# First gate and up pass of a streaming encoder layer, its cells reordered to the order in which inputs arrive

### What is the reference?

```python
def half_swiglu(x, g, w_in, w_out):
    h = rmsnorm(x, g)
    gate, up = jnp.split(h @ w_in, 2, axis=-1)
    return x + 0.5 * ((jax.nn.silu(gate) * up) @ w_out)

def layer(x, hist, p):
    x = half_swiglu(x, norm_ffn1, ffn1_w_in, ffn1_w_out)     # the change is in this one
    h = rmsnorm(x, norm_mix)
    u, q, k, v, ga, gb = jnp.split(h @ w_in, SPLITS, axis=-1)
    ...
    x = x + (g_a * (ya @ w_pool_proj) + g_b * (yb @ w_attn_proj)) @ w_out
    x = half_swiglu(x, norm_ffn2, ffn2_w_in, ffn2_w_out)
    return x, new_pool, new_k, new_v
```

### What does the change do?

The 25 cells of the first quarter of the first feed-forward run in the order of a list `FIRST`: (0,0) alone, then blocks 0 to 2 on groups 0 and 1 by turns, blocks 0 to 2 on group 2, block 3 on groups 0 to 2, and so on, groups 3 and 4 brought in later. Four tables say after which cell (by its place in the list) the squares, statistics, roots and scaled tiles of the coming group stand on their engines. TensorE waits for each scaled tile by itself where it waited for the last of the group. Group 0 is loaded in four pieces and alone by SyncE; GpSimd waits for its second piece, then loads weight blocks and the other x groups in one list on its own queue.

```diff
--- before.py
+++ after.py
@@ -78,14 +78,32 @@
+FIRST = [(0, 0), (0, 1), (1, 0), (1, 1), (2, 0), (2, 1), (0, 2), (1, 2), (2, 2), (3, 0), (3, 1), (3, 2),
+         (0, 3), (1, 3), (2, 3), (3, 3), (4, 0), (4, 1), (4, 2), (4, 3), (0, 4), (1, 4), (2, 4), (3, 4), (4, 4)]
+FIRST_LOADS = ["w0", "x1", "w1", "w2", "x2", "w3", "x3", "w4", "x4", "w5", "w6"]
+
+SQUARES = {0: [(1, range(8))], 4: [(2, range(4))], 5: [(2, range(4, 8))], 8: [(3, range(4))], 9: [(3, range(4, 8))],
+           15: [(4, range(4))], 16: [(4, range(4, 8))]}
+STATS = {0: [(1, range(8))], 5: [(2, range(8))], 9: [(3, range(4))], 10: [(3, range(4, 8))],
+         16: [(4, range(4))], 17: [(4, range(4, 8))]}
+ROOTS = {0: 1, 5: 2, 10: 3, 17: 4}
+NORMED = {0: [(1, range(8))], 5: [(2, range(8))], 10: [(3, range(4))], 11: [(3, range(4, 8))],
+          18: [(4, range(4))], 19: [(4, range(4, 8))]}
+
+
+def pieces(g):
+    return 4 if g < 2 else 2
+
+
 def ffn_steps(f):
 
 
     for qi, js in enumerate(QUARTERS):
         head = js[:HEAD[f]] if qi == 0 else []
-        for g in range(NG):
-            for j in head:
-                yield "gu", qi, j, g
+        for j, g in FIRST if (f, qi) == (1, 0) else [(j, g) for g in range(NG) for j in head]:
+            yield "gu", qi, j, g
         for j in js[len(head):]:
             for g in range(NG):
                 yield "gu", qi, j, g
@@ -286,7 +304,7 @@
     KP = signal("sample_keys")
 
     COL = signal("colv_in", 16)
-    XIN = [[signal("x_in%d%d" % (g, hf), 16) for hf in range(2)] for g in range(NG)]
+    XIN = [[signal("x_in%d%d" % (g, hf), 16) for hf in range(pieces(g))] for g in range(NG)]
     RING = [signal("ring%d" % i, 16) for i in range(NSLOT)]
     WO = [signal("wo%d" % i, 16) for i in range(2)]
     IDN = signal("ident_in", 16)
@@ -363,7 +381,6 @@
                     j, g = a, b
                     i = blk0 + j
                     n = ns[g]
-                    pe.wait_ge(HN, norm, g, KC - 1)
                     pe.wait_ge(RING[i % NSLOT], "w", i)
                     w = wblk(i)
                     for half in range(2):
@@ -371,12 +388,14 @@
                             pe.wait_ge(*ffn_empties[f, kind, qi, a, b, half])
                         bk = ffn_bank[f, kind, qi, a, b, half]
                         for kc in range(KC):
+                            pe.wait_ge(HN, norm, g, kc)
                             mm = T.matmul(ps[:, bk, 0:n], lhsT=w[:, kc, 128 * half:128 * half + 128],
                                           rhs=hT[:, kc, c0s[g]:c0s[g] + n], start=(kc == 0), stop=(kc == KC - 1))
                         mm.then_inc(*GU(f, j, g, half))
-                    if f == 1 and qi == 0 and g + 1 < NG and j in (1, 2):
-                        for kc in range(4 * j - 4, 4 * j):
-                            stat(1, g + 1, kc)
+                    if f == 1 and qi == 0:
+                        for x, kcs in STATS.get(FIRST.index((j, g)), []):
+                            for kc in kcs:
+                                stat(1, x, kc)
                     if f == 2 and qi == 0 and j == 0 and g == 0:
                         for kc in (6, 7):
                             stat(3, NG - 1, kc)
@@ -610,7 +629,7 @@
             lo, n = (LOC[g], MN[g]) if k == 3 else (0, GW)
             t = sqx[kc] if k == 1 else sqt[kc % NSQ]
             if k == 1:
-                act.wait_ge(XIN[g][kc // 4], "x")
+                act.wait_ge(XIN[g][kc * pieces(g) // KC], "x")
                 if g:
                     act.wait_ge(ST, 1, g - 1, kc)
             else:
@@ -649,12 +668,13 @@
                     S.activation(out=slt[i % 3][:, 0:n], in_=ps[:, ffn_bank[f, kind, qi, a, b, 0], 0:n],
                                  func=AF.Silu).then_inc(*SI(f, j, g))
                     i += 1
-                    if f == 1 and qi == 0 and g + 1 < NG:
-                        if j < 2:
-                            for kc in range(4 * j, 4 * j + 4):
-                                square(1, g + 1, kc)
-                        elif j == 2:
-                            rstd(1, g + 1)
+                    if f == 1 and qi == 0:
+                        at_ = FIRST.index((j, g))
+                        for x, kcs in SQUARES.get(at_, []):
+                            for kc in kcs:
+                                square(1, x, kc)
+                        if at_ in ROOTS:
+                            rstd(1, ROOTS[at_])
                 elif f == 1 and qi == 3:
                     square(2, a, b)
                     if b == 1 and a:
@@ -759,7 +779,7 @@
             lo, n, gcol = (LOC[g], MN[g], C_G3) if k == 3 else (0, GW, C_G1 if k == 1 else C_G2)
             dve.wait_ge(RS, k, g)
             if k == 1:
-                dve.wait_ge(XIN[g][kc // 4], "x")
+                dve.wait_ge(XIN[g][kc * pieces(g) // KC], "x")
             V.scalar_tensor_tensor(
                 out=hT[:, kc, C0[g] + lo:C0[g] + lo + n], in0=X[g][:, kc, lo:lo + n],
                 scalar=cv_[:, gcol + kc:gcol + kc + 1], in1=rst[norm_at[k, g] % 2][:, 0:n], op0=ALU.mult,
@@ -778,9 +798,10 @@
                                     in0=ps[:, ffn_bank[f, kind, qi, a, b, 1], 0:n], in1=slt[i % 3][:, 0:n],
                                     op=ALU.mult).then_inc(*MU(f, j, g))
                     i += 1
-                    if f == 1 and qi == 0 and g + 1 < NG and j in (3, 4):
-                        for kc in range(4 * j - 12, 4 * j - 8):
-                            normed(1, g + 1, kc)
+                    if f == 1 and qi == 0:
+                        for x, kcs in NORMED.get(FIRST.index((j, g)), []):
+                            for kc in kcs:
+                                normed(1, x, kc)
                     if f == 2 and i <= 5:
                         for x in (28 + 2 * i, 29 + 2 * i):
                             normed(3, x // 8, x % 8)
@@ -1004,8 +1025,17 @@
                 if f == 1 and qi == 0:
                     load_wo(1, 1)
 
-        for i in range(NSLOT):
-            load(i)
+        def load_x(g):
+            n = KC // pieces(g)
+            for x in range(pieces(g)):
+                G.dma_start(out=X[g][:, n * x:n * x + n, :], in_=xin[:, g, n * x:n * x + n, :]).then_inc(*XIN[g][x]("x"))
+
+        pool.wait_ge(XIN[0][1], "x")
+        for x in FIRST_LOADS:
+            if x[0] == "w":
+                load(int(x[1]))
+            else:
+                load_x(int(x[1]))
         G.dma_start(out=cb[:, 2, :], in_=ident).then_inc(*IDN("ident"))
         G.dma_start(out=Wpw[:], in_=pw).then_inc(*PWI("pw"))
         ffn(1)
@@ -1111,9 +1141,9 @@
         Q, sp = nc.sync, Engine(nc.sync)
 
         Q.dma_start(out=cv_[:], in_=colv).then_inc(*COL("colv"))
-        for g in range(NG):
-            for hf in range(2):
-                Q.dma_start(out=X[g][:, 4 * hf:4 * hf + 4, :], in_=xin[:, g, 4 * hf:4 * hf + 4, :]).then_inc(*XIN[g][hf]("x"))
+        for x in range(4):
+            Q.dma_start(out=X[0][:, 2 * x:2 * x + 2, :], in_=xin[:, 0, 2 * x:2 * x + 2, :]).then_inc(*XIN[0][x]("x"))
+        sp.wait_ge(XIN[NG - 1][1], "x")
         Q.dma_start(out=o_kc_s, in_=ck).then_inc(*OUT("kc"))
         Q.dma_start(out=o_vc_s, in_=cv).then_inc(*OUT("vc"))
         for g in range(NG):
```

### What did one profiled run look like?

How to read it: one execution, slowest core, us unless ns; L and a number is a source line. 1 busy time by engine, 2 the same in 40 slices (tenths; PEclk the granted TensorE clock), 3 DMA queues, 4 the chain that set the end, 5 groups by cost and what they waited for, 6 DMA issues and landing times.

```text
span 1513.3 us, 23147 instructions; the slowest of 8 cores (1510.5 to 1513.3 us)
## 1 busy us (share of the span) xinstructions
PE 1439.8 (95%) x8317; PEld 788.5 (52%) x8317; DVE 626.2 (41%) x1191; ACT 388.3 (26%) x638; POOL 129.2 (9%) x202
## 2 busy tenths in 40 slices
PE   4788999999999988996999999999999999999999
PEld 1344555555555545553777555545555555555554
DVE  1324523522532276554666444465253252243225
ACT  3341011011011255664555222243101101100110
POOL 1001000000000006734000000000000000000000
PEclk9889999999999999998999999999999999999999
DMA  9706051051002232206111452205512304100005
GB/s 214 173 0 89 17 81 32 1 82 31 15 15 40 43 164 80 35 15 93 26 29 29 118 147 42 51 27 79 89 28 38 61 15 63 35 15 1 1 22 209
DMA packets 43727, 88.81 MB, mean 59 GB/s; under 512 B 25472, under 2 KB 27072, under 8 KB 42336
## 3 DMA queue, kind: packets, MB, share of 16 engines
q0 software_dynamic: 16464, 48.14, 19.9%
q1 hardware_dynamic: 27152, 39.18, 8.0%
HBM read 114.97 MB, written 18.38 MB: 88 GB/s over the span
## 4 chain that ended last, share of the span: by engine, by line
PE 92%; DVE 3%; ACT 2%; issue 2%; DMA 1%; POOL 0%; DVEq 0%; ACTq 0%; SPq 0%; POOLq 0%
PE ps L374 42%; PE ps L393 21%; PE ps L455 5%; PE ps L547 4%; PE ps L575 4%; PE ps L581 4%; PE ps L598 3%; DVE hT L763 2%; PE ps L558 2%; PE ps L356 1%; PE ps L516 1%; PE ps L480 1%; DMA X<-xin 1%; ACT rstd L635 1%; PE ps L442 1%
## 5 line engine op out<-in xcount | busy, mean ns | idle before, releaser
L374 PE MATMUL ps<-hT,ring 128*128 128x448 bf16 (+1 forms) x3520 | 662.0, 351 | 26.8 <-DVE hT L763 25.9
L374 PEld LDWEIGHTS ps<-hT,ring 128*128 128x128 bf16 x3520 | 347.1, 99 | 339.4 <-issue 43.5
L777 DVE TENSOR_TENSOR Abuf<-ps,sl 128x448 bf16<-128x448 f32 (+1 forms) x220 | 134.4, 611 | 528.0 <-PE ps L374 508.6
L393 PE MATMUL ps<-Abuf,Wo 128*128 128x448 bf16 (+1 forms) x1760 | 330.9, 347 | 0.0
L649 ACT ACTIVATE sl<-ps 128x448 bf16<-128x448 f32 (+1 forms) x220 | 117.3, 534 | 754.2 <-PE ps L374 753.9
L393 PEld LDWEIGHTS ps<-Abuf,Wo 128*128 128x128 bf16 x1760 | 172.2, 98 | 150.7
L796 DVE SCALAR_TENSOR_TENSOR X<-ps,X 128x448 f32<-128x448 f32 (+1 forms) x320 | 195.6, 611 | 118.4 <-PE ps L393 115.3
L982 POOL DMA_DIRECT2D ring<-wst x71 | 38.2, 541 | 1089.7 <-PE ps L374 767.2
L455 PE MATMUL ps<-hT,ring 128*128 128x448 bf16 (+2 forms) x480 | 93.8, 346 | 0.0
L763 DVE SCALAR_TENSOR_TENSOR hT<-X,colv,rstd 128x448 bf16<-128x448 f32 (+1 forms) x120 | 76.5, 669 | 26.0 <-ACT rstd L637 26.0
L455 PEld LDWEIGHTS ps<-hT,ring 128*128 128x128 bf16 x480 | 47.4, 99 | 38.7
(11 more groups left out here) (95 smaller groups left out, 782.2 us busy)
## 6 DMA issues: line engine op xcount, KB each, us to landing
ring<-wst POOLq DMA_DIRECT2D x63, 512.0 KB, 5.8
Wo<-wo POOLq DMA_DIRECT2D x12, 768.0 KB, 14.6
X<-xin SPq DMA_DIRECT2D x10, 896.0 KB, 31.2
xsp<-X SPq DMA_DIRECT2D x5, 1792.0 KB, 5.8
X<-xsp SPq DMA_DIRECT2D x5, 1792.0 KB, 18.8
y_out<-X SPq DMA_DIRECT2D x6, 896.0 KB, 3.6
ring<-wst POOLq DMA_DIRECT2D x8, 384.0 KB, 7.2
Wo<-wo POOLq DMA_DIRECT2D x4, 512.0 KB, 19.1
```

Of the source, the lines that this page charges most:

```text
L374: mm = T.matmul(ps[:, bk, 0:n], lhsT=w[:, kc, 128 * half:128 * half + 128], rhs=hT[:, kc, c0s[g]:c0s[g] + n], start=(kc == 0), stop=(kc == ...
L393: mm = T.matmul(ps[:, bk, 0:n], lhsT=Wo[qi % 2][:, jj, 128 * m:128 * m + 128], rhs=Abuf[:, jj, c0s[g]:c0s[g] + n], start=(jj == 0), stop=( ...
L777: V.tensor_tensor(out=Abuf[:, j - QUARTERS[qi][0], c0s[g]:c0s[g] + n], in0=ps[:, ffn_bank[f, kind, qi, a, b, 1], 0:n], in1=slt[i % 3][:, 0:n],
```

### How fast was the old version?

| what | us |
|---|---|
| three runs of the kernel before | 1687.8, 1515.09, 1802.6 (median 1687.8) |
| profiled execution, its own time | 1514.32 |
| its span, slowest core (all: 1510.5 to 1513.3) | 1513.3 |
| TensorE busy in the span | 1439.8 (95%) |
| VectorE / ScalarE / GpSimd busy | 626.2 / 388.3 / 129.2 |
| mean granted TensorE clock of the cores | 0.985 to 0.986 |

### What was predicted before the run?

TensorE was taken as starved in the first pass and as the bound behind it. 15.7 + 82 + 2.7 + 11.8 + 8.6 + 3.7 + 1.6 = 126 us against 138.7 turned 1515 into 1502 us, range 1494 to 1511.

### Faster or slower?

About level: a run takes 0.35% less time than it did.

| | before | after |
|---|---|---|
| median of 8 runs | 1515.14 us | 1509.91 us |
| ratio, 95% interval | | 0.9965 (0.9953 to 0.9978) |
| span, slowest core of the profiled execution | 1513.3 us | 1509.3 us |
| spans of all cores | 1510.5 to 1513.3 us | 1505.0 to 1509.3 us |
| end of the first pass (first out-projection matmul) | 138.74 us | 133.74 us |

The kernel is 5.2 us faster, 0.35%. The forecast was 13 us; 1509.91 us lies in the range given, but the gain is well under half of what was forecast. Three of these sixteen executions were disturbed ones (1687.8 and 1802.6 us before, 1795.04 us after), and the ratio leaves them out.

What follows compares the result with a forecast made beforehand.

Steps and rivals of the forecast that it cites:

- first cell starts: First pass, group 0 loaded nearly alone: TensorE starts on its first scaled tile near 15.7 us, 10 us earlier.
- pace of the first cell: Cell (0,0) runs at VectorE's pace, 0.6 us a tile, and ends near 21.4 us; 2.7 us in the sum.
- lost at group 1: Squares behind the first silu, then statistics, function load, Ln, Exp: cell (0,1) starts only near 30.5 us; 11.8 us lost.
- lost at group 2: Four squares, the root and all tiles stand behind cell (2,1), right ahead of their use; about 8.6 us lost.
- lost at group 3: Group 3 of the first pass comes ahead of need; 3.7 us lost.
- lost at group 4: Group 4 of the first pass comes ahead of need; 1.6 us lost.
- starvation of TensorE: TensorE starves in the first feed-forward's first quarter and bounds the kernel behind it; gains there should reach the end.
- Groups 3 and 4 come ahead of need: 3.7 and 1.6 us lost: In the first pass, groups 3 and 4 come ahead of need, losing only 3.7 and 1.6 us.
- The rival named: x1 on GpSimd's queue lands near 45 us, not 21; cell (0,1) some 21 us later, about 1523 us; no chance given.

### Why the kernel gained 5 us and not 13

The main cause: the gain comes from the waits per scaled tile, and the places that the new order of cells gives the norms eat most of it. In the kernel before, with these waits alone, the time was 1499.96 us, 15 us faster. The whole change takes 1509.91. The norms of groups 3 and 4 moved two to three cells earlier in the changed kernel gave 1498.95 us: the late places at groups 3 and 4 alone cost 11 us.

The forecast named a gain from the start of the cells and a loss at each group. A cell is one weight block times one group of tokens, 16 matmuls, 3.03 us at the full rate; a group's cells read the eight scaled tiles that end its norm, and that norm stands between the cells of the groups ahead. The prediction summed an end of the first pass at 126 us; it was 133.7. Point by point, from the slowest core's trace (stretches less 3.03 us a cell and 0.19 us a statistics matmul):

| term | forecast | measured |
|---|---|---|
| first cell starts | 15.7 | 18.2 |
| pace of the first cell | 2.7 | 2.6 |
| lost at group 1 | 11.8 | 11.2 |
| lost at group 2 | 8.6 | 8.2 |
| lost at group 3 | 3.7 | 6.6 |
| lost at group 4 | 1.6 | 5.2 |

With the work itself, just under 82 us, the measured column gives the 133.7 us within rounding.

- That the pass is bound by starvation of TensorE, and that what is won there reaches the end, was right. In all eight kernels the time moved as the end of the pass did, within about 2 us.
- The start was 2.5 us late, because the price of the first weight block was left out: it was taken to be there when group 0 is. Group 0's norm was in time, its first scaled tile started at 15.29 us. The block landed at 17.9 us, 8.3 us after its issue at 9.62, while the rest of group 0 and, from 0.7 us later, group 1 were being loaded beside it; blocks of this size took 5.4 us in the median over the whole kernel. Loading it earlier does not help: with the block issued from the start the kernel took 1512.16 us, since then group 0's last piece lands at 14.4 us and not at 11.9. The late start is not the main error: on core 6 cells started at 15.83 us, as forecast, and its pass still ended at 130.70.
- Groups 1 and 2, the large losses, were sized well. Their squares, root and tiles stand right ahead of their use. These losses are a price of the new order and its tables. Held against the kernel before with the waits per tile alone, the change is 5.7 us ahead after its start and first cells, then loses 11.3 us more at groups 1 and 2 (11.2 and 8.2 us, not 4.6 and 3.5) and 3.9 us more at groups 3 and 4. So even with the norms of groups 3 and 4 in better places, new order and loads together are only 1 us ahead of the waits alone (1498.95 against 1499.96 us).
- "Groups 3 and 4 come ahead of need: 3.7 and 1.6 us lost" is the step that failed, by 6.5 us of the 7.7. The prediction gives no working for the two sizes. The norms did not come ahead of need. At group 3 the function load, the Ln and the Exp behind the last statistics took until 80.7 us, and the group's first cell could have started at 81.0: it ran at the pace of the tiles, 0.6 us each, and then at half clock, 8.0 us where a cell takes 3.03. At group 4 the root was ready at 110.1 us and the first tile began at 112.57, behind a product on VectorE that waits for a silu, and that for a second function load, back to the silu; the second half of the tiles stood behind one more product. Then came matmuls at half clock there too. With both norms moved two to three cells earlier, the pass ended 11.8 us earlier, near 6.6 and 5.2 together, and the second load, which still stood ahead of the tiles, cost next to nothing: at group 3, TensorE waited 0.2 us for a tile in all.
- The sum had no term of its own for the waits per tile. It had the first cell of a group start on the first tile and run at the tiles' pace, and so did not see that these waits are the part that pays: undone in the changed kernel, the time was 1520.41 us, 10.5 us more.
- The rival named, a group 1 that lands near 45 us because it shares a queue with the weights, did not come about: its last piece landed at 24.85 us, and its squares began at 23.13 us without a wait for the load.
- That 1509.91 us lies in the range of 1494 to 1511 us is owed to the width of the range; the sum missed by more than half of the gain.

The function load took 1.28 us in every place of both kernels. The Trainium skill, "ScalarE: Activation LUTs", section "What ACT_TABLE_LOAD costs", gives 1283 ns for it, which the trace agrees with, and another 1380 ns of drain for each switch. The trace differs there: the load that ends at 108.75 us is followed by the Ln at 108.77, and the load at 110.09 starts 0.02 us behind the Exp (109.49 plus 0.58); so here a switch costs the 1.28 us of the load.

The clock is part of the sizes. Matmuls of 448 columns were 0.189 us apart at a granted clock of 1.00 and 0.37 us at 0.50, the two levels of 2.4 and 1.2 GHz. Behind each gap of the kernel before, 13 matmuls stood 0.37 us apart before the full rate came back. Before, the granted clock was 0.83 over 40 to 80 us, with idle gaps of 4.8 us; with the waits per tile alone, where single matmuls break up these gaps, it was 0.91 and 1.00. The Trainium skill, "TensorE: Matmul & The Clock Gate", section "What's actually happening", has the same two levels, the lower one for an idle TensorE; the trace agrees, with its 0.37 us behind the gaps and 0.189 us otherwise. Whether the broken gap keeps the clock up in itself was not tried apart from the matmuls it moves.

Still open: how much of the 11.2 and 8.2 us at groups 1 and 2 an earlier place of their norms would give back. That was not tried, and neither was the new order with the old loads and well-placed norms.

### What carries over to other kernels?

Undo each part of a bundled change alone: here moving one wait into the loop was worth 15 us, and the rest together took 10 of them away. When work for the next stage is put between the steps of this one, follow each engine's own order up to the first use, count everything that stands ahead there, such as a switch of the function table back for the work between, and leave a cell or two of room: here that room was worth 11 us. A consumer that waits for each tile can win more than the few instructions it starts early: here each gap took 7 to 8 matmuls, 1.5 us at the full rate, and the groups moved 2.8 us closer together.

### What did the runs show of the hardware that was not expected?

- With the same program the cores differ in when their first loads land. In the changed kernel the first cell started between 15.83 us (core 6) and 18.17 us (core 7), the pass ended at 130.70 and 133.74 us, and the spans were 1505.0 and 1509.3 us. The metric takes the slowest, so up to 4 us of what the earliest core won were not counted.
- The weight blocks of one queue landed one behind the other, about 6 us apart, while the queue of the token groups was busy beside them. So a late start of the queue is not made up: with group 0 loaded alone first, in the old order, the blocks were issued 7.2 us later (8.79 against 1.56 us), and the fifth still landed 6.8 us later (45.9 against 39.1 us).
- A wait of 4.8 us broken up by single matmuls 0.6 us apart kept the granted clock at 1.00 in two gaps of four (60 to 80 and 100 to 120 us of the kernel before with the waits per tile); in the other two stretches it was 0.91.
- Of the first 16 cell matmuls of the changed kernel, 5.58 us in all, the first 14 stood 0.37 us apart, the half rate, although the granted clock of 10 to 20 and 20 to 30 us is recorded as 1.00 and 0.99. The record of the clock is no guide there; the matmuls' own spacing is.
